# Three groups of SBUF buffers moved by 32 bytes, in a two-layer transformer step on one core

### Which function is being tuned?

```python
# first block
hn = rmsnorm(x, mix_norm_g)
h = x + nsa_mixer(hn, ...)            # projections in, attention, then  o @ w_out
z = rmsnorm(h, ffn_norm_g) @ w_in     # the FFN, up
a, b = z[..., :D_FF], z[..., D_FF:]   # D_FF = 5632
h = h + (silu(a) * b) @ w_out         # the FFN, down; (silu(a) * b) are its features
h = rmsnorm(h, final_norm_g)
...
# second block: y_a from the mLSTM (2048 wide), y_b from the pooling (1024 wide)
m = sigmoid(g_a) * (y_a @ w_proj_mlstm) + sigmoid(g_b) * (y_b @ w_proj_pool)
out = h + rmsnorm(m @ w_out, norm_post_w)
```

### What was edited?

Each `sb` call takes the next piece of SBUF, in the order of the calls within a scope, at a size rounded up to 32 bytes. A `_lead` buffer is eight float32 per partition, 32 bytes, and nothing reads or writes it. The change takes away the two that stood ahead of `f_hl` and ahead of `ya_hl`, and puts one ahead of `o_hl`. All buffers behind them in the same scope move with them: `f_a` and `f_b`; `yb_hl`, `m_hl` and the buffers of the mLSTM and the merge; the buffers of the attention. After it `o_hl`, `f_hl`, `ya_hl`, `yb_hl` and `m_hl` start at a multiple of 64 bytes, where before each started 32 bytes past one. `x_hl`, `w_hl` and everything else declared ahead of these scopes stay where they are. No instruction is added, removed or moved.

```diff
         with ExitStack() as s1c:
+            o_lead = sb("o_lead", [P, 8], scope=s1c)
             o_hl = sb("o_hl", [P, HEADS, 2, S], F32R, scope=s1c)
             prob = [sb(f"prob{n}", [P, PCOLS], scope=s1c) for n in range(2)]
             prob_t = sb("prob_t", [P, 2, TRI], scope=s1c)
...
     with ExitStack() as s2:
-        f_lead = sb("f_lead", [P, 8], scope=s2)
         f_hl = sb("f_hl", [P, FKT, 2, S], F32R, scope=s2)
         f_a = sb("f_a", [P, FT, S], scope=s2)
         f_b = sb("f_b", [P, FT, S], scope=s2)
 
     with ExitStack() as s3:
-        ya_lead = sb("ya_lead", [P, 8], scope=s3)
         ya_hl = sb("ya_hl", [P, KT, 2, S], F32R, scope=s3)
         yb_hl = sb("yb_hl", [P, 2 * len(POOLS), 2, S], F32R, scope=s3)
         with ExitStack() as s3a:
```

### What does the profiler show before the change?

One profiled execution on the slowest core, in us unless ns is written; L12 is line 12 of the kernel. 1 busy time (PEld: TensorE's weight loads), 2 busy tenths in 40 slices (PEclk: granted clock), 3 DMA queues, 4 the chain that ended last, 5 costly groups with the idle time before them and its releaser, 6 DMA issues.

```text
span 2154.9 us, 34222 instructions
## 1 busy us (share of the span) xinstructions
PE 2144.7 (100%) x12210; PEld 1875.6 (87%) x12210; DVE 1402.0 (65%) x1840; ACT 1045.4 (49%) x1371; POOL 68.8 (3%) x145
## 2 busy tenths in 40 slices
PE   9999999999999999999999999999999999999998
PEld 8888889888888888888888888888888888888886
DVE  7766655766666666645556777867777676566564
ACT  6565555544444444434445555444454454444443
POOL 1001221000000000000000000000000000000000
PEclk9999999999999999999999999999999999999999
DMA  8585333555656566565555555545555555555554
GB/s 297 186 271 192 120 128 128 185 186 185 195 169 205 181 196 191 173 200 186 186 185 181 166 169 194 185 158 194 186 176 177 169 191 181 191 188 188 184 200 137
DMA packets 109319, 396.60 MB, mean 184 GB/s; under 512 B 12387, under 2 KB 12403, under 8 KB 109105
## 3 DMA queue, kind: packets, MB, share of 16 engines
q1 hardware_dynamic: 106848, 386.97, 55.3%
q0 software_dynamic: 2240, 8.38, 1.2%
q10 hardware_dynamic: 144, 0.03, 0.0%
HBM read 390.87 MB, written 2.13 MB: 182 GB/s over the span
## 4 chain that ended last, share of the span: by engine, by line
PE 99%; DMA 0%; ACT 0%; POOL 0%; POOLq 0%; issue 0%; SPq 0%
PE set L1534 51%; PE set L1542 26%; PE set L1560 4%; PE set L1566 2%; PE set L1506 2%; PE set L1505 2%; PE set L1504 2%; PE set L1490 1%; PE set L1492 1%; PE set L1491 1%; PE misc L1677 1%; PE set L1648 1%; PE misc L1750 1%; PE misc L1736 1%; PE misc L1897 0%; PE misc L1752 0%
## 5 line engine op out<-in xcount | busy, mean ns | idle before, releaser
L807 DVE TENSOR_TENSOR w_hl<-raw,w_hl 128x1024 fp32r<-128x1024 f32 x729 | 886.6, 1225 | 574.3 <-ACT w_hl L485 568.4
L485 ACT ACTIVATE w_hl<-raw 128x1024 fp32r<-128x1024 f32 x729 | 762.2, 1056 | 798.8 <-PE set L1542 354.7
L1534 PE MATMUL set<-x_hl,w_hl 128*128 128x512 f32 x3520 | 857.2, 393 | 0.0
L1534 PEld LDWEIGHTS set<-x_hl,w_hl 128*128 128x128 f32 x3520 | 644.5, 188 | 124.6 <-issue 0.7
L1542 PEld LDWEIGHTS set<-x_hl,w_hl 128*128 128x128 f32 x3520 | 452.9, 191 | 18.6 <-issue 0.9
L1542 PE MATMUL set<-x_hl,w_hl 128*128 128x256 f32 x3520 | 462.9, 283 | 0.0
L1534 PE MATMUL set<-f_hl,w_hl 128*128 128x512 f32 x704 | 172.7, 396 | 0.0
L1534 PEld LDWEIGHTS set<-f_hl,w_hl 128*128 128x128 f32 x704 | 129.3, 188 | 28.1
L492 ACT ACTIVATE cross<-set 128x512 f32<-128x512 f32 (+1 forms) x142 | 83.2, 586 | 124.2 <-PE set L1534 112.0
L1542 PEld LDWEIGHTS set<-f_hl,w_hl 128*128 128x128 f32 x704 | 90.1, 188 | 4.3
L1560 PE MATMUL set<-w_hl,x_hl 128*128 128x512 f32 x384 | 92.9, 391 | 0.0
(11 more groups left out here) (318 smaller groups left out, 1792.0 us busy)
## 6 DMA issues: line engine op xcount, KB each, us to landing
raw<-in_weights SPq DMA_DIRECT2D x730, 512.0 KB, 4.1
bias_g<-bias POOLq DMA_DIRECT2D x4, 572.0 KB, 3.9
cur<-in_cur POOLq DMA_DIRECT2D x4, 535.0 KB, 3.6
h<-in_x SPq DMA_DIRECT2D x4, 512.0 KB, 7.4
bias<-u_dram POOLq DMA_DIRECT2D x1, 2048.0 KB, 15.0
out<-y_t SPq DMA_DIRECT2D x8, 256.0 KB, 2.4
post_row<-in_post POOLq DMA_DIRECT2D x1, 1024.0 KB, 6.5
w<-in_w POOLq DMA_DIRECT2D x1, 256.0 KB, 4.8
```

The source lines that it names most:

```text
L485: a(high, whole, ACT.Copy).then_inc(hi_ready, 1)
L807: tt(low, whole, high.bitcast(F32), ALU.subtract).then_inc(lo_ready, 1)
L1534: last = mm(out[:, f * 2 * S:(f + 1) * 2 * S], w[:, 0, c], hl[:, kt, :, :], start=first and k == 0, stop=low_first, skip_group_check=True)
```

### How fast was the old version?

| | |
|---|---|
| median of 3 runs | 2156.36 us (2156.34 to 2156.58) |
| the profiled execution | 2156.56 us, its span 2154.9 us |
| chain that ended last | PE 99% of the span |
| busy, share of the span | PE 100%, PE's weight loads 87%, VectorE 65%, ScalarE 49%, GpSimd 3% |
| granted TensorE clock | 0.999 of full speed |
| wide matmuls that move `x_hl` / `f_hl` / `ya_hl` / `yb_hl` / `o_hl` (with as many narrow ones) | 3520 / 704 / 256 / 128 / 128 |
| narrow matmuls on `o_hl` in groups of three (L1490 to L1492) | 384 |
| wide matmuls with `m_hl` stationary (L1504 to L1506, L1518 to L1520) | 384 |

### What was predicted before the run?

The prediction took TensorE to bound the kernel, through the pace of matmuls reading moved tensors. Its terms, 6.1 + 2.3 - 0.4 = 8.0 us of gain, gave 2148.4 us, range 2146.5 to 2152.5 us.

### Faster or slower?

Change in run time: -0.16%.

| | before | after |
|---|---|---|
| median, same chip, 20 runs each | 2156.40 us (2156.33 to 2156.82) | 2153.01 us (2152.94 to 2153.09) |
| span of the profiled execution | 2154.9 us | 2151.3 us |

The ratio is 0.9984, with an interval of 0.9978 to 0.9991: faster by 3.4 us, 0.16%, where 8.0 us had been forecast. That is outside the predicted range of 2146.5 to 2152.5 us.

A forecast was written before the change was run, and what follows sets the result against it.

The forecast's parts named there:

- That TensorE sets the end, and that only the pace of the matmuls could pay: Whole kernel: waits put 99% of the span on TensorE; only addresses move, so gain comes only through matmuls reading moved tensors.
- That x_hl is quicker because it lies at a multiple of 64 bytes, and that the moved tensors would take its pace (6.1 us): Wide and narrow matmuls on f_hl, ya_hl, yb_hl, o_hl: 0.08 us back per two chunks, 76 times, 6.1 us.
- That m_hl as the stationary operand would gain 2.3 us: Last projection: 384 matmuls with m_hl stationary go from 233 ns to x_hl's 227 ns each, gaining 2.3 us.
- That the narrow matmuls on o_hl would lose 0.4 us: Attention's output: 384 narrow matmuls on o_hl may lose 1 ns each, 0.4 us.
- The strongest way to the other side: Matmuls on moved tensors: alignment not the cause, wide ones stay, narrow ones slow, adding 1.5 us: 2157.9 us; no separate chance.

### Why was the prediction wrong?

**The main cause.** In these runs the pace of the matmuls does not follow from a tensor's own alignment to 64 bytes. It follows from the distance, modulo 256 bytes, between the activation and the weights of the same matmuls. With the weights and the buffers of the incoming chunks moved by 128 bytes against all activations (modulo 256), x_hl and ya_hl exchanged their paces (x_hl from 5.57 to 5.61 us for two chunks, ya_hl from 5.62 to 5.56) and the kernel took 2160.62 us instead of 2153.01; with only the buffers of the incoming chunks moved it stayed at 2153.03. The change put f_hl, ya_hl, yb_hl and m_hl at a distance of 128, not at x_hl's 0, and o_hl at 192. Hence 3.4 us, from 2156.40 to 2153.01 us, instead of 8.0. By the starts of the matmuls 2.3 us came from the wide and narrow ones in turn, 0.1 us from m_hl and 1.8 us from o_hl's narrow ones in groups of three; a new wait for GpSimd took back 1.1 us, and 0.3 us are spread over the rest.

What the runs showed of each distance (the activation's start less that of the weights, modulo 256), for two chunks (sixteen wide matmuls of 512 columns and sixteen narrow ones of 256; medians worked out from the traces' starts):

| distance | wide, us | narrow, us | together | seen on |
|---|---|---|---|---|
| 0 | 3.65 | 1.91 | 5.57 | x_hl; f_hl, yb_hl, o_hl where put there; f_hl and ya_hl with the weights moved |
| 64 | 3.67 | 1.88 | 5.56 | o_hl with the weights moved |
| 128 | 3.72 | 1.90 | 5.62 | f_hl, ya_hl after the change; x_hl with the weights moved |
| 160 | 3.75 | 1.90 | 5.65 | o_hl, f_hl, ya_hl, yb_hl before |
| 192 | 3.73 | 1.82 | 5.55 | o_hl after the change; ya_hl where put there |

**That TensorE sets the end, and that only the pace of the matmuls could pay:** right for the gain, while a new wait cost something too (below). The chain of waits puts 99% on it before and after, and by the starts in the two traces 4.2 us of matmul time went (o_hl 2.56, f_hl 0.97, ya_hl and yb_hl 0.59, m_hl 0.07).

**That x_hl is quicker because it lies at a multiple of 64 bytes, and that the moved tensors would take its pace (6.1 us):** this is the step that failed. The measurement behind it was sound, x_hl did run 0.08 us ahead on two chunks, but every slower tensor shared one residue, so that it could not tell 64 bytes from a larger unit or an absolute place from a relative one. Instead of 6.1 us the wide-and-narrow matmuls gave 2.3 us: 0.97 on f_hl, 0.59 on ya_hl and yb_hl, 0.78 on o_hl. With f_hl, yb_hl, o_hl and m_hl really put at x_hl's distance (and ya_hl at 192) the kernel took 2148.38 us, which is what had been forecast for this change, and term by term: 6.0 us on the wide and narrow matmuls, 2.4 us on m_hl, and a loss of 0.45 us on o_hl's groups of three, against 6.1, 2.3 and 0.4. The size of the prize was right, the place where it lies was not.

**That m_hl as the stationary operand would gain 2.3 us:** wrong for the same reason. It gained 0.07 us, since 233 ns a matmul hold at a distance of 160 and of 128 alike; at 0 they became 227 ns, and 2.4 us came.

**That the narrow matmuls on o_hl would lose 0.4 us:** wrong in sign. They went from 120 to 113 ns in the stretch that was compared, and by 4.6 ns each on average over all 384, 1.8 us in all, because at a distance of 192 a narrow matmul is quicker than at 160 or at 0 (about 120 ns at either). With o_hl at 0 they did lose, 0.45 us.

**Not foreseen:** the quicker matmuls on o_hl made VectorE's split of a chunk meet GpSimd's last multiplication of an attention head 15 ns too early. GpSimd took 1.68 us for it instead of 0.61 us, and TensorE waited 1.01 us. With the lead ahead of o_hl as the only change the same wait appeared, and with o_hl at a distance of 0 or 64 it did not. By the starts of the matmuls the wait took back 1.08 of the 4.2 us. With the buffers that GpSimd works on left at their old address modulo 256 the wait stayed (2153.11 us), and two of ten runs of that kernel took 2152.0 and 2152.2 us: its cause is the moment, not the address of these buffers. That the two runs had no wait is inferred from their times. The Trainium skill (SBUF — State Buffer, Who interferes with whom) says that a VectorE instruction with two SBUF inputs contends with a GpSimd instruction that reads SBUF, and that issue order decides who blocks. The traces agree: the subtraction has two SBUF inputs; first in by 15 ns it took its usual 1.23 us and GpSimd 1.07 us longer, and in the trace before, second by 0.28 us, it was itself lengthened, to 1.41 us.

**The strongest way to the other side** was that x_hl is quicker for another reason than its alignment, so that the moved tensors' wide matmuls stay and only their narrow ones become slower, with 2157.9 us. Its first half was true. The second was not: the other distances have paces of their own, and none that the change chose was worse in sum than 160.

On the cause the Trainium skill (TensorE: Matmul & The Clock Gate, Step-by-step: what each phase is for) says that loading the next tile's weights doesn't steal SBUF read bandwidth from the running matmul. The measurement speaks against independence of the two here: with the same instructions the wide matmuls follow each other at 227 ns at a distance of 0 (from the sixth of a group on) and at 231 to 238 ns at 160, and what changes it is where the weights lie relative to the streamed operand. What is shown is the dependence on that distance, that the incoming buffers have no part in it, and that at a distance of 0 the pace is the same (226.7 ns) whether ScalarE and VectorE work or not. The loads' own times follow the distance too: for the narrow matmuls a load took 191 ns at a distance of 0 and 188 ns at 128 and 160, on x_hl and f_hl alike. That two reads of TensorE itself get into each other's way is the reading that is left; no run took the loads away to prove it, so the mechanism behind the distance stays open.

### What carries over to other kernels?

Where TensorE is busy throughout and reloads weights for every matmul, the start of the moving operand relative to the stationary one is worth a trial: the padding is a few bytes for each partition and no instruction, and here, for one wide and one narrow matmul in turn, distances of 0, 64 and 192 modulo 256 bytes beat 128 and 160 by 1 to 2% of the matmul time. Compare the pace from group to group in one loop, and before a slower group is put down to one property of its address, list all the properties that the slow ones share. Expect a stage that becomes quicker to meet other engines at another moment: one collision of 1 us took back a quarter of the gain.

### What did the runs show of the hardware that was not expected?

- The intervals are periodic, not noisy. On x_hl (distance 0) a group of sixteen wide matmuls runs 233, 236, 228, 232, 231 ns and then 227 ns to its end, in the median of 158 groups; f_hl at 0, in another run and another part of SBUF, shows the same row to within 1 ns, and x_hl at 128 (234, 233, 232, 229, 230, 230, 237 ns, and on like that) nearly that of f_hl at 128 (234, 233, 232, 229, 230, 230, 238 ns).
- The modulus is 256 bytes as far as these runs go: before the change o_hl lies 160 and f_hl 416 bytes past the weights modulo 512, and both show 5.65 us; with o_hl at 192 and ya_hl, in another run, at 448 both show 5.55 us. Distances of 0 and 128, and of 64 and 192, show different paces.
- The best distance is not the same for both widths: of the five tried it is 0 for 512 columns (227 ns), and 192 for 256 columns (113 ns against 120 at 0).
